# First attention: group 0's compressed scores in PSUM bank 5, group 1's first query products ahead of the turned compressed probabilities

## The edit

Group 0's compressed scores and turned compressed probabilities go to bank 5 in place of bank 7; the other groups keep bank 7. At each u the query products are issued before the turned compressed probabilities. The query product of pair 2 no longer waits for the copy of the turned compressed probabilities (cpt); the transposes of unit 0, the first to write bank 5 afterwards, wait for it instead.

```diff
--- before.py
+++ after.py
@@ -462,6 +462,9 @@
             if group + 1 == NG or not 2 <= m < 10:
                 return []
             return [(2 * group + 2 + k // KD, k % KD) for k in (2 * m - 4, 2 * m - 3)]
+
+        def compressed_bank(g):
+            return ps[7] if g else ps[5]
 
         def group_at(t, before):
 
@@ -1067,7 +1070,7 @@
                         wait_queries(pe, layer, pair // 2)
                         if pair >= 2:
                             pe.wait_ge(S["qt"], pair)
-                            if layer == 0 and pair % 2 == 0:
+                            if layer == 0 and pair % 2 == 0 and pair > 2:
                                 pe.wait_ge(S["cpt"], pair // 2)
                     m = pair % 2
                     ins = mm(out[:, :], query_weights(layer, pair // 2)[:, k, m * P:(m + 1) * P], HT[:, k, :], k == 0, k == KD - 1)
@@ -1093,6 +1096,8 @@
                     if u:
                         pe.wait_ge(S["pta"], u)
                         pe.wait_ge(S["ptb"], u)
+                    elif layer == 0:
+                        pe.wait_ge(S["cpt"], 1)
                     for a in range(2):
                         for k in range(ext // P):
                             last = nc.tensor.transpose(ps[4 + a][:, k * P:(k + 1) * P], LP[:, u % 4, a, k * P:(k + 1) * P],
@@ -1124,14 +1129,14 @@
                         pe.wait_ge(S["qt"], pair + 1)
                         for i in range(NT):
                             o = i * P + pair % 2 * 2 * NCP
-                            last = mm(ps[7][:, o:o + 2 * NCP], QT[:, pair % 4, i * P:(i + 1) * P],
+                            last = mm(compressed_bank(g)[:, o:o + 2 * NCP], QT[:, pair % 4, i * P:(i + 1) * P],
                                       KCB[:, g, :, :].rearrange("p a n -> p (a n)"), True, True)
                     last.then_inc(S["cscore"], 1)
 
                 def turn_compressed(g):
                     pe.wait_ge(S["cprob"], g + 1)
                     for i in range(NT):
-                        last = nc.tensor.transpose(ps[7][:, i * P:(i + 1) * P], Pc[:, i, :, :].rearrange("p h n -> p (h n)"),
+                        last = nc.tensor.transpose(compressed_bank(g)[:, i * P:(i + 1) * P], Pc[:, i, :, :].rearrange("p h n -> p (h n)"),
                                                    ident[:, :])
                     last.then_inc(S["cturn"], 1)
 
@@ -1144,10 +1149,10 @@
                 for u in range(n_units + LAG + 1):
                     if u < n_units:
                         scores(u)
+                        for pair, k in query_steps(layer, u):
+                            query(pair, k, ps[7])
                         if layer == 0 and u == 2:
                             turn_compressed(0)
-                        for pair, k in query_steps(layer, u):
-                            query(pair, k, ps[7])
                     if 0 <= u - LAG < n_units:
                         turns(u - LAG)
                     if layer == 0:
@@ -1507,7 +1512,7 @@
                     act.wait_ge(S["cturn"], g + 1)
                     if g:
                         act.wait_ge(S["pv"], U[0] * (2 * g - 1) + 1)
-                    nc.scalar.activation(PcT[:, :], ps[7][:, :], ACT.Copy).then_inc(S["cpt"], 1)
+                    nc.scalar.activation(PcT[:, :], compressed_bank(g)[:, :], ACT.Copy).then_inc(S["cpt"], 1)
 
                 query(0, ps[7])
                 query(1, ps[6])
@@ -1741,7 +1746,7 @@
                     dve.wait_ge(S["cscore"], g + 1)
                     if g:
                         dve.wait_ge(S["cturn"], g)
-                    link(nc.vector.tensor_tensor(Pc[:, :, :, :], ps[7][:, :].rearrange("p (i h n) -> p i h n", i=NT, h=HPG),
+                    link(nc.vector.tensor_tensor(Pc[:, :, :, :], compressed_bank(g)[:, :].rearrange("p (i h n) -> p i h n", i=NT, h=HPG),
                                                  BC[:, :, :, g * HPG:(g + 1) * HPG].rearrange("p i n h -> p i h n"), ALU.add))
                     link(nc.vector.tensor_reduce(least, Pc[:, :, :, :], AX.X, ALU.min))
                     nc.vector.tensor_tensor(Pc[:, :, :, :], Pc[:, :, :, :], least.unsqueeze(3).to_broadcast([P, NT, HPG, NCP]),
```

## What the kernel has to compute

```python
proj = h @ w_in
q, kc, vc, ksl, vsl, kw, vw, gl = jnp.split(proj, NSA_SPLITS, axis=-1)
...
k_cmp = compress_blocks(kc, k_pos, k_w1, k_w2)
v_cmp = compress_blocks(vc, v_pos, v_w1, v_w2)
...
lg_c = jnp.einsum('bghqd,bgnd->bghqn', qblk, k_cmp).astype(jnp.float32) * ATTN_SCALE + bias_c
p_c = masked_softmax(lg_c, dist_c >= 0)
o_c = jnp.einsum('bghqn,bgnd->bghqd', p_c.astype(v_cmp.dtype), v_cmp)
...
return g[..., 0:1] * o_c + g[..., 1:2] * o_s + g[..., 2:3] * o_w
```

## Baseline

| | us |
|---|---|
| median of three runs | 1101.96 |
| profiled execution, its own time | 1100.84 |
| its span | 1099.1 |
| TensorE (PE) busy in it | 962.4 (88%) |
| VectorE (DVE) busy | 510.8 (46%) |
| ScalarE (ACT) busy | 288.4 (26%) |
| GpSimd (POOL) busy | 231.8 (21%) |
| TensorE's share of the chain that ended last | 80% |

### Its profile

How to read it: one execution, slowest core, us unless ns; L and a number is a source line. 1 busy time by engine, 2 the same in 40 slices (tenths; PEclk the granted TensorE clock), 3 DMA queues, 4 the chain that set the end, 5 groups by cost and what they waited for, 6 DMA issues and landing times.

```text
span 1099.1 us, 16349 instructions
## 1 busy us (share of the span) xinstructions
PE 962.4 (88%) x6297; PEld 487.9 (44%) x6297; DVE 510.8 (46%) x1301; ACT 288.4 (26%) x818; POOL 231.8 (21%) x316
## 2 busy tenths in 40 slices
PE   5999997989898889879999938999989879999940
PEld 4446763555555544453333316445544453333310
DVE  1245833575658634462333246444434462333327
ACT  1122213454545620211211103244530211112100
POOL 4100111343434510011112101054530010211101
PEclk9999998989999999889999978999999979999985
DMA  8999963245533043355899655020352364899742
GB/s 321 405 358 364 382 248 115 96 135 202 201 96 97 1 188 158 139 204 219 344 418 401 247 212 174 17 79 20 110 210 121 129 248 171 330 414 405 299 162 103
DMA packets 65742, 234.83 MB, mean 214 GB/s; under 512 B 7959, under 2 KB 22383, under 8 KB 51163
## 3 DMA queue, kind: packets, MB, share of 16 engines
q1 hardware_dynamic: 56540, 210.29, 50.3%
q0 software_dynamic: 9120, 23.43, 5.8%
HBM read 223.10 MB, written 25.27 MB: 226 GB/s over the span
## 4 chain that ended last, share of the span: by engine, by line
PE 80%; DVE 9%; DMA 5%; issue 3%; ACT 2%; POOL 1%; SPq 0%; POOLq 0%; DVEq 0%; ACTq 0%
PE ps L903 71%; PE ps L1098 4%; PE ps L1267 2%; DMA tokens<-X 2%; DVE X L2046 1%; DVE WORK L1773 1%; DMA O<-answers 1%; PE ps L1171 1%; PE ps L1305 1%; DMA WORK<-tokens,slot_rows 1%; DMA X<-in_x 1%; ACT WORK L1522 1%; DVE stats L2051 1%; ACT HT L1563 1%; DMA answers<-WORK,slot_rows 0%
## 5 line engine op out<-in xcount | busy, mean ns | idle before, releaser
L903 PE MATMUL ps<-ring,HT 128*32 128x512 f32 (+2 forms) x1856 | 294.1, 591 | 7.9 <-DVE HT L2000 5.5
L903 PE MATMUL ps<-HT,ring 128*128 128x512 f32 x320 | 152.7, 614 | 4.7 <-ACT G L1510 3.1
L903 PEld LDWEIGHTS ps<-ring,HT 128*32 128x32 f32 (+1 forms) x1856 | 93.3, 117 | 117.0 <-issue 108.2
L1522 ACT ACTIVATE WORK<-WORK,mins 128x128 f32<-128x128 f32 (+5 forms) x192 | 101.2, 528 | 134.6 <-DVE mins L1773 134.5
L903 PE MATMUL ps<-ring,O 128*128 128x512 f32 (+1 forms) x288 | 118.9, 572 | 0.7 <-ACT O L1547 0.7
L805 POOL TENSOR_SCALAR WORK<-WORK,small,GT 128x128 f32<-128x128 f32 (+3 forms) x128 | 84.4, 670 | 149.7 <-DVE small L1781 149.5
L903 PE MATMUL ps<-KTV,HT 128*32 128x512 f32 x576 | 89.5, 616 | 6.2 <-ACT HT L1563 6.2
L903 PEld LDWEIGHTS ps<-HT,ring 128*128 128x128 f32 x320 | 57.2, 191 | 77.0 <-issue 73.9
L1098 PE MATMUL ps<-ident,WORK 128*128 128x128 f32 x432 | 67.2, 284 | 21.1 <-ACT G L1534 15.1
L903 PEld LDWEIGHTS ps<-ring,O 128*128 128x128 f32 x288 | 55.9, 206 | 60.1 <-issue 59.2
L1098 PEld LDWEIGHTS ps<-ident,WORK 128*128 128x128 f32 x432 | 50.6, 144 | 67.2 <-issue 37.8
(11 more groups left out here) (236 smaller groups left out, 1084.8 us busy)
## 6 DMA issues: line engine op xcount, KB each, us to landing
ring<-in_ada_w SPq DMA_DIRECT2D x80, 512.0 KB, 5.6
ring<-in_moe_w_gate SPq DMA_DIRECT2D x24, 1024.0 KB, 11.8
ring<-in_moe_w_up SPq DMA_DIRECT2D x24, 1024.0 KB, 14.3
ring<-in_moe_w_down SPq DMA_DIRECT2D x24, 1024.0 KB, 9.6
KTV<-in_moe_w_gate SPq DMA_DIRECT2D x8, 1024.0 KB, 9.3
KTV<-in_moe_w_up SPq DMA_DIRECT2D x8, 1024.0 KB, 11.3
KTV<-in_moe_w_down SPq DMA_DIRECT2D x8, 1024.0 KB, 12.3
ring<-in_ada_w SPq DMA_DIRECT2D x2, 3072.0 KB, 18.9
```

The lines of the kernel that those rows point to most:

```text
L903: return nc.tensor.matmul(out, lhsT, rhs, start=start, stop=stop)
L1522: last = nc.scalar.activation(p, p, ACT.Exp, scale=-1.0, bias=mins_of[:, u % 4, a:a + 1], accum_out=sums_of[:, u % 4, a:a + 1])
```

## A guess before measuring

Around 175 us TensorE was taken to bound the kernel. Removed idle of 1.04 + 3.08 = 4.1 us, with 0.2 us off for reopened waits, was entered as 1101.96 - 4.0 = 1098.0 us, range 1096.2 to 1100.6.

## Measured

Faster: a run takes 0.67% less time than it did.

The changed kernel takes 1093.92 us (median of nine runs, 1091.85 to 1099.53) against 1102.5 us of the kernel before in nine runs (1099.53 to 1105.6). The ratio is 0.9933, 95% interval 0.9917 to 0.9948: 7.4 us faster, between 5.7 and 9.2. Two more series of the unaltered changed kernel gave 0.9938 (0.9916 to 0.9961) and 0.9937 (0.9923 to 0.9952). The gain is clear of noise and nearly twice the 4.0 us forecast; the time lies under the stated range.

What follows compares the result with a forecast made beforehand.

Steps and rivals of the forecast that it cites:

- The removed idle: At unit 2 in the first attention, TensorE's idle of 1.04 + 3.08 = 4.1 us goes, with work the same.
- The weights in time: Query weights issued at 169.70 land in 5.3 us, near 175.0, before unit 2's scores end at 175.66.
- no cost of the new wait: Unit 0's transposes wait for the bank 5 copy only after 182, when it is done (about 180.8): costs nothing.
- The predicted end of the copy: ScalarE's copy of turned probabilities out of bank 5 would be done at about 180.8 us.
- the predicted end of the turn: TensorE would turn the compressed probabilities, ready near 176.6, until about 180.5 us, behind the query work.
- worth up to half a microsecond more: Granted clock, 0.50 from 178 to 182 us, may come back earlier with TensorE busy from 174.5: up to 0.5 us.
- The gain should stay: Other engines' work shifts too and TensorE is busy 10.00 of 10 us from 190, so the gain should stay.
- 0.2 us for waits that reopen: Allowance of 0.2 us taken off the gain for waits that reopen.
- The range: Whole kernel: 1096.2 to 1100.6 us around the predicted 1098.0 us.
- The opposite risk: TensorE catches up with the softmax chain, clock drops once more, about 1102.5 us; within 0.2% 0.13, slower 0.03.

## Review

### Why the prediction was wrong: the idle time was right, the clock was priced too low

The main cause of the measured outcome is that TensorE no longer waits, early in the first attention, for the first group's compressed softmax: 1.0 us before the turn and 3.1 us for the copy out of the shared bank, on a path where TensorE is otherwise full. That is 4.1 us of the 7.4 us gained, and 5.6 us with the work that then runs at the full clock. Three traces of the changed kernel have neither wait, and with the old order and wait put back and only bank 5 kept, both return and the kernel takes 1102.77 us, a ratio of 1.0003 (0.9987 to 1.0019).

- **The removed idle, 4.1 us.** Right. It was 1.04 + 3.08 us in the trace of before (4.0 to 4.6 us over the three traces with the old waits), and both are gone. The sum took 0.2 us off 4.1 and then went on with 4.0; by its own terms it is 3.9 us and 1098.1 us, which changes nothing in the outcome. With the turn put back ahead of the queries the kernel took 1097.8 us (ratio 0.9957), so the missing wait and the order each bring a part.
- **The weights in time, and no cost of the new wait.** Right. The queries started right behind the scores of unit 2 (176.34 after scores at 175.71), and unit 0's transposes started at 182.84 with the copy started at 181.37 and 0.57 us long. The predicted end of the copy, 180.8 us, did not fit the predicted end of the turn, 180.5 us, which the copy has to follow; the real one, 181.94 us, still left 0.90 us.
- **The clock, "worth up to half a microsecond more" and counted as nothing.** This is the step that failed: the term was mis-sized. The forecast put unit 3's scores 6.0 us after those of unit 2; in the three traces of the changed kernel it was 4.68, 5.69 and 4.68 us, because less of the work runs at half clock: in the third of them the four query records took 3.47 us in place of 3.75 and the turn 0.85 in place of 1.11. Taken over the stage, from ScalarE's second copy of query products to VectorE's first copy of transposed probabilities, the change saves 18.3 - 12.7 = 5.6 us (means of three traces each), of which 4.1 is idle and 1.5 the clock, what is left of the difference (1.4 if the idle time is averaged over the three old traces too). That the clock has such a price was shown apart: with the order and the waits of before, and only the idle time filled with matmuls that nobody needs, the granted clock stayed at 1.00 and the kernel was 2.5 us faster (0.9977, 0.9965 to 0.9989). The Trainium skill, on the page TensorE: Matmul & The Clock Gate, section Part 1: The HAM clock gate, says that the default state is throttled and activity releases the throttle; the trace agrees, with a granted clock of 1.00 from 172 to 192 us where the idle time was filled, and 0.50 from 176 to 184 us where TensorE was idle for part of it.
- **"The gain should stay", less 0.2 us for waits that reopen.** The direction was right, and no wait that the change could have reopened is seen: from 190 to 200 us TensorE is busy 10.00 of 10 us as before. Two traces of the changed kernel wait for ScalarE's copies of turned probabilities as long as the first trace of before does (15.1 us behind the stage); the third has one wait of 2.05 us more, at 284 us, and the kernel before, traced again, has the like at the same place, 100 us behind the stage (1.48 us). The measured gain, 7.4, 6.8 and 6.9 us in three series (each one minus the ratio, times the time before), is on average 1.4 us more than the 5.6 us of the stage. Behind the stage the traces of the changed kernel are 908.2, 908.1 and 911.2 us long, and those with the old order and waits 911.5, 912.7 and 911.5. The clock drops later in the kernel in some executions and not in others.

  Over all executions with a recorded clock, half-clock time (span times what the mean granted clock lacks to 1, divided by 0.5) is on average 119.9 us in 21 executions of the changed kernel and 128.6 us in 47 of the one before: 8.7 us less, with a standard error of 1.6. Three traces of each put 6.8 us of that between 172 and 192 us, which leaves 1.9 us for the rest of the kernel, about as much as that error. Whether the change makes later drops rarer or three traces drew luckily stays open; 5.6 us lies in two of the three intervals (4.3 to 9.3 and 5.3 to 8.5) and just under the first (5.7 to 9.2).
- **The range.** 1096.2 to 1100.6 us was built around one trace, as if all terms but the waits were fixed. The missing 1.5 us of the clock alone led to its lower edge (1101.96 - 5.6 = 1096.4), and the same kernel, traced twice, differs by 1.0 us in this stage alone. The clock in the stage does not explain the whole miss: of the 7.4 us measured, 4.1 is idle, 1.5 the clock and 1.8 is left without a cause that a run shows.
- **The opposite risk**, that TensorE would catch up with the softmax chain and lose its clock in one more place, did not occur within the stage: its time at the low level became shorter. The granted clock (the third number from the end) over 172 to 192 us is 0.74 in the first trace of before, and 0.83 and 0.91 in the second and third of the changed kernel.

```profile
172.00:192.00 20.00, 13.48 (x44) 5.75 (x44) 10.42 (x36) 6.68 (x24) 4.37 (x8) 0.74 0.43 144
```

```profile
172.00:192.00 20.00, 17.60 (x70) 8.33 (x71) 12.55 (x43) 9.20 (x31) 5.64 (x10) 0.83 0.47 156
172.00:192.00 20.00, 17.60 (x75) 8.16 (x74) 13.31 (x43) 9.55 (x31) 5.64 (x10) 0.91 0.49 157
```

From these rows, 0.26 x 20 / 0.5 = 10.4 us at half clock before, and 0.17 x 20 / 0.5 = 6.8 us and 0.09 x 20 / 0.5 = 3.6 us after.

Much later in the kernel the clock does differ, both ways. ScalarE's last two copies of heads out of PSUM in the second attention lie 4.62 us apart in the first trace of before (granted clock 1.00 over 804 to 816 us) and 5.87 us apart in the third of the changed kernel (0.86 over 800 to 812 us):

```profile
807.14 0.58 ACT L1547 ACTIVATE O<-ps 128x512 f32<-128x512 f32 x1
811.76 0.60 ACT L1547 ACTIVATE O<-ps 128x512 f32<-128x512 f32 x1 [0.88 <-PE ps L903]
```

```profile
802.51 0.58 ACT L1552 ACTIVATE O<-ps 128x512 f32<-128x512 f32 x1
808.38 0.60 ACT L1552 ACTIVATE O<-ps 128x512 f32<-128x512 f32 x1 [1.49 <-PE ps L906]
```

That is a drop in one more place, in two of the three traces of the changed kernel and in none of the three with the old order and waits. In layer 1's mixture of experts it is the other way round. VectorE's first wait there for an expert's activation, the bracket of the row, takes 12.33 us in the first trace of before and 11.21 us in the third of the changed kernel:

```profile
913.78 0.42 DVE L2010 TENSOR_TENSOR WORK<-WORK,ps 128x256 f32<-128x256 f32 x1 [12.33 <-ACT WORK L1583]
```

```profile
909.09 0.42 DVE L2015 TENSOR_TENSOR WORK<-WORK,ps 128x256 f32<-128x256 f32 x1 [11.21 <-ACT WORK L1588]
```

The granted clock around it, over 16 us, the same two traces:

```profile
896.00:912.00 16.00, 9.90 (x64) 4.04 (x68) 5.46 (x12) 4.19 (x9) 2.18 (x2) 0.68 0.20 57
```

```profile
892.00:908.00 16.00, 9.71 (x69) 3.49 (x72) 5.84 (x13) 4.19 (x9) 2.59 (x2) 0.79 0.21 57
```

All three traces of the changed kernel have 11.2 to 11.3 us here, and the three with the old order and waits 12.0 to 12.4 us, with granted clocks of 0.79 and 0.68. The kernel before with only its idle time filled shows both as the changed kernel does (5.88 and 11.27 us), so neither needs the new order. Why the low stretches differ is not shown, and three traces of each are few.

The wait had to move with the bank and could not only be dropped: ScalarE has to copy the turned probabilities out before TensorE writes their bank again. The Trainium skill's page PSUM — Partial Sum Buffer, section PSUM bank collisions raise a hardware error, asks to guard PSUM by bank (and quadrant) with semaphores, not by address. No run here leaves such a wait out.

### What to carry to other kernels

When an in-order engine waits twice for a side chain that shares a buffer with its next independent work, give the side chain a buffer that is free at that moment and put the independent work in the first gap: 4.1 us of idle went, and the bank alone brought nothing (1.0003). Price TensorE's gap as the idle plus what runs at half clock behind it: here 4.1 and about 1.5 us. With the order unchanged, filling the gaps with unused matmuls gave 2.5 us. Before sizing a small change from one trace, count how often the clock falls elsewhere, since one such place moved the time by 1.1 to 1.3 us from one trace to another.

### What the runs showed of the hardware that was not expected

- After the same 2.6 us wait near 345 us the clock fell in one trace of a kernel (mean 0.91 over 340 to 360 us) and stayed in another (1.00), and with it the stretch between ScalarE's fourth and sixth copy of heads went from 54.2 to 55.4 us. The Trainium skill, page TensorE: Matmul & The Clock Gate, section Part 1: The HAM clock gate, says of a kernel's start that the number of slow matmuls varies from run to run; the traces here show such a variation behind a wait in the middle of a kernel, worth that 1.2 us.
- After the 2.4 us wait ahead of the scores of unit 2 (the scores just before the compressed probabilities are turned) the clock did not fall at once: in four traces these four records still took 0.70 us, and in three others 1.15 to 1.23 us.
- The start of the stage wanders from 169.6 to 177.3 us over eight traces; in the latest, TensorE waited 2.9 us for sums over loaded ada_w. It explains how one span of the changed kernel, 1097.8 us, came so close to the 1099.1 us of before.
